# Two-layer encoder on one core: the plain differences of the normalised sequences on GpSimd, the sums that build on them on VectorE

## The chip, the cores and the metric

One core of one Trainium2 chip runs the whole program. The metric is the device time of one execution in microseconds (us); the median of three executions of the kernel before is 2392.59 us.

## The reference, cut to what matters

Two sequences (512 tokens each, with 16 learned tokens in front, 528 in all) go through two layers that share their weights. Layer 0 mixes with latent attention and a gated convolution, layer 1 with grouped-query attention; after each mixer comes a feed-forward part, which is where the change lies:

```python
def swiglu(h, w1, w3, w2):
    return (jax.nn.silu(h @ w1) * (h @ w3)) @ w2
...
        h = h + swiglu(rms_norm(h, ffn_norm_g[l]), ffn_w1[l], ffn_w3[l], ffn_w2[l])
```

The model width is 1024 (eight chunks of 128), the hidden width 2816 (22 chunks of 128, taken as 11 pairs).

## The kernel before, in words

All tensors are f32. Every matrix product is made of three fp32r products of rounded parts: ScalarE rounds an operand to its high part, and VectorE (activations) or GpSimd (weights) subtracts that from the operand for the low part. Activations lie feature-major: 128 features on the partitions, tokens along the free axis, 528 columns per sequence in layer 0 and 512 in layer 1.

The output projection of the mixer and the feed-forward part form one "tail" per layer (`tail_steps`). TensorE walks a list of steps, numbered `e`. Steps 0 to 31 are the output projection, steps 32 to 47 are the first pair of hidden chunks, computed plainly, and from step 48 (`UPS`) on come the ten other pairs. Each step has one weight block of 128x512, and for the first 55 steps block `n` belongs to step `n`. From step 48 on, a 2x2 block product (two halves of the features, two sequences) is formed from seven products instead of eight. For that it needs combinations of the weights, which GpSimd makes (`three_combos`, `fourth_combo`), and combinations of the normalised activations, the four tensors t0 to t3 per feature chunk `j` of 0 to 3:

- t0 = x(j, sequence 1) - x(j, sequence 0)
- t1 = x(j+4, sequence 1) - t0
- t2 = x(j+4, sequence 1) - x(j, sequence 1)
- t3 = x(j+4, sequence 0) - t1

One set of four buffers, `tt`, holds them, so chunk `j` is made (`make_t`), rounded on ScalarE (`round_t`, line 2288) and split on VectorE (`split_t`, line 2539) before chunk `j+1` is begun. The high and low parts go where `x_lo` and `x_hi` lay. The unrounded activations `x_raw` share their memory with `x_hi`, so the rounding of chunk 2 waits until the tensors of chunks 0 to 2 are made, and that of chunk 3 until all are.

The order of work is written out by hand per engine, and each engine takes its instructions strictly in that order:

- VectorE: `make_t(j)` and `split_t(j)` stand ahead of steps 38, 40, 42 and 44. The sums of steps 35, 39, 43 and 47 are drained out of PSUM by line 2610, so the drain of step 43 stands behind `split_t(2)` and the drain of step 47 behind `split_t(3)`.
- ScalarE: the weight block of step `e + 5` is rounded (line 2235) when step `e` is done; `round_t(0)` to `round_t(3)` stand behind the blocks 44, 46, 49 and 51. Its copy of the first sum out of PSUM (`copy_first`, line 2279) stands behind the rounding of the four hidden tensors, which waits for the drain of step 47.
- GpSimd: splits each rounded weight block in turn (line 2239), with the three combinations of the first unit behind block 45 and the fourth (line 2372) ahead of block 51.
- TensorE waits ahead of each step for the split of its weight block, for the drain of whatever was in its PSUM place, and in steps 50, 51, 53 and 54 for the low parts of the t tensors, chunk by chunk. In layer 0 step 48 takes the PSUM place of step 43, and step 50 that of step 47. In both layers step 52 takes the place that `copy_first` empties.

```python
                    if e in (38, 40, 42, 44):
                        make_t((e - 38) // 2)
                        split_t((e - 38) // 2)
...
                            if st.i in (1, 3, 4, 6):
                                pe.wait_ge(t_split, 4 * k + {1: 2, 3: 1, 4: 3, 6: 4}[st.i])
```

Of the kernel before, what the change touches and what calls it, by code (L numbers as in the profile page):

```python
# [11 lines left out]
ALU = mybir.AluOpType  # L12
# [80 lines left out]
def program(nc, x_prompt, x_sample, meta_tokens, mix_norm_g, ffn_norm_g, mla_w_in, mla_q_a_g, mla_kv_a_g,  # L93
# [3 lines left out]
    with ctx:  # L97
# [17 lines left out]
        def sem(name):  # L115
            in_use.append(nc.alloc_semaphore(name=name))
            return in_use[-1]
# [48 lines left out]
        V, A, G, T = nc.vector, nc.scalar, nc.gpsimd, nc.tensor  # L166
# [1939 lines left out]
        def tail_steps(tail, attention, gain_number, squares_after):  # L2106

            layer, name = tail.layer, tail.name
# [6 lines left out]
            gain = gain_cols[:, gain_number * KC:(gain_number + 1) * KC]  # L2115
            (rounded, split, combined, done, drained, act_drained, silued, multiplied, u_rounded, u_split,
             squared, summed, means, rstd_ready, rows, row_ready, scaled, xhat, x_rounded, x_split,
             t_made, t_rounded, t_split, sq_after, sum_after) = (sem(f"{name}_{x}") for x in (
                 "rounded", "split", "combined", "done", "drained", "act_drained", "silued", "multiplied", "u_rounded",
                 "u_split", "squared", "summed", "means", "rstd_ready", "rows", "row_ready", "scaled", "xhat", "x_rounded",  # L2120
                 "x_split", "t_made", "t_rounded", "t_split", "sq_after", "sum_after"))
            a = [[a_bufs[2 * m + s][:, 0:nn] for s in range(SEQS)] for m in range(2)]
            tt = [t[:, 0:nn] for t in t_bufs]
            tt_acc, tt_sq, tt_row = tt[0], tt[1:3], tt[3]
# [21 lines left out]
            def x_of(c, s):  # L2146
                return x_raw[:, c, s * LEN:s * LEN + nn]
# [54 lines left out]
            def combo(kind, unit):  # L2202
                a11, a21, a22, a12 = (raw_at(r) for r in tail.unit_raws[unit])
                return {"S1": c_bufs[0][:, 0:HALF_UNIT], "S2": c_bufs[1][:, 0:HALF_UNIT], "S3": a21, "S4": a12}[kind]
# [49 lines left out]
            def scalar(act):  # L2254
# [26 lines left out]
                def round_t(j):  # L2281
                    if j == 2:

                        act.wait_ge(x_split, 16)
                        act.wait_ge(t_made, 12)
                    for i in range(4):
                        act.wait_ge(t_made, 4 * j + (4 if j == 3 else i + 1))
                        A.activation(t_part(i, j, 0), tt[i], ACT.Copy).then_inc(t_rounded, 1)

                def silu_half(p, i):  # L2290
# [10 lines left out]
                for e, st in enumerate(steps):  # L2301
# [40 lines left out]
                    if squares_after and e >= len(steps) - 16:  # L2342
                        x = e - (len(steps) - 16)
# [8 lines left out]
            def gpsimd(pool):  # L2352
                def arrived(r):
                    pool.wait_ge(loaded[r % RAW], 16 * (r // RAW + 1))

                def three_combos(unit, n):

                    a11, a21, a22, _ = tail.unit_raws[unit]
                    for r in (a11, a21, a22):
                        arrived(r)  # L2360
                    pool.wait_ge(split, n)
                    G.tensor_tensor(combo("S1", unit), raw_at(a21), raw_at(a22), ALU.add).then_inc(combined, 1)
                    pool.wait_ge(combined, 4 * unit + 1)
                    G.tensor_tensor(combo("S2", unit), combo("S1", unit), raw_at(a11), ALU.subtract).then_inc(combined, 1)
                    G.tensor_tensor(combo("S3", unit), raw_at(a11), raw_at(a21), ALU.subtract).then_inc(combined, 1)

                def fourth_combo(unit, n):

                    pool.wait_ge(split, n)
                    pool.wait_ge(combined, 4 * unit + 2)  # L2370
                    _, _, _, a12 = tail.unit_raws[unit]
                    G.tensor_tensor(combo("S4", unit), raw_at(a12), combo("S2", unit), ALU.subtract).then_inc(combined, 1)

                for n, (kind, at) in enumerate(blocks):
                    if n < 4:
                        continue
                    if kind == "S1":
                        fourth_combo(at, n)
                    split_block(pool, n)
                    if n == UPS - 3:  # L2380
                        three_combos(0, n)
                    if n + 1 < len(blocks) and blocks[n + 1][0] == "S2" and n > UPS + 1:
                        three_combos(blocks[n + 1][1], n)

# [106 lines left out]
            def vector(dve):  # L2491
# [30 lines left out]

                def make_t(j):

                    dve.wait_ge(xhat, 16)
                    if j:
                        dve.wait_ge(t_made, 4 * j)
                        dve.wait_ge(t_split, 4 * j)
                    V.tensor_tensor(tt[0], x_of(j, 1), x_of(j, 0), ALU.subtract).then_inc(t_made, 1)
                    dve.wait_ge(t_made, 4 * j + 1)  # L2530
                    V.tensor_tensor(tt[1], x_of(j + 4, 1), tt[0], ALU.subtract).then_inc(t_made, 1)
                    dve.wait_ge(t_made, 4 * j + 2)
                    V.tensor_tensor(tt[2], x_of(j + 4, 1), x_of(j, 1), ALU.subtract).then_inc(t_made, 1)
                    V.tensor_tensor(tt[3], x_of(j + 4, 0), tt[1], ALU.subtract).then_inc(t_made, 1)

                def split_t(j):
                    for i in range(4):
# [16 lines left out]
                for e, st in enumerate(steps):  # L2554
# [40 lines left out]
                    if st.kind in ("out", "down"):  # L2595
# [4 lines left out]
                        if squares_after and e >= len(steps) - 16:  # L2600
                            x = e - (len(steps) - 16)
# [133 lines left out]
```

## Time and profile before

| what | value |
|---|---|
| median of three executions | 2392.59 us (2389.8 to 2394.23) |
| the profiled execution, its own time | 2391.01 us |
| its span in the trace | 2389.2 us |
| TensorE busy | 97% of the span |
| VectorE, GpSimd, ScalarE busy | 53%, 52%, 38% |
| feed-forward start of layer 0 (steps 32 to 52) | about 542 to 613 us |
| the same of layer 1 | about 1684 to 1752 us |

Columns of the rows further down: in a timeline, the start and the duration in us, the engine, the line, the operation, the tensors out<-in, the shape, a count of merged instructions, and in brackets how long the engine had been idle before it and what released it. Two merged instructions on one engine can overlap by a little, since an instruction is issued before the one ahead of it has fully ended.

### The profile page before, as it was taken

The page shows a single profiled execution, that of the slowest core. Times are in us where ns is not written, and L with a number is a line of the kernel's source. Part 1 is how long each engine was busy: PE and PEld are TensorE (multiplying, and loading weights), DVE is VectorE, ACT ScalarE, POOL GpSimd, SP SyncE. Part 2 cuts the span into 40 slices and gives each one's busy share as a digit, 9 for nine tenths or more (in the row PEclk, how much of TensorE's full clock was granted, in tenths as well). Part 3 has the DMA queues.
Part 4 walks back from the last instruction along what each step waited for, and adds up shares of the span by engine and source line. Part 5 has one row for each costly group of instructions (what it writes and reads, how often), then busy time and mean ns, then how long its engine had stood idle before and what let it go on. Part 6 is the DMA issues. An engine that isn't in the chain of part 4 may idle for free. (4 is left out here: it accounts for less than half of the span.)

```text
span 2389.2 us, 37799 instructions
## 1 busy us (share of the span) xinstructions
PE 2314.5 (97%) x14683; PEld 2111.2 (88%) x14683; DVE 1257.0 (53%) x2025; ACT 907.9 (38%) x1927; POOL 1241.6 (52%) x1030
## 2 busy tenths in 40 slices
PE   7999989999999999999998998999999999999998
PEld 7999978999999999999997878888878888888886
DVE  5221467458544444444457468865854444444444
ACT  5124566545222222222225446664532222222222
POOL 1344388545555555555533336664555555555551
PEclk9999999999999999999998999999999999999999
DMA  5131000532111111111102000023211111111111
GB/s 204 45 123 45 22 19 27 172 88 68 50 47 52 50 54 54 54 49 54 45 19 88 27 2 1 1 73 92 80 49 53 48 50 54 53 49 53 54 53 75
DMA packets 186209, 137.20 MB, mean 57 GB/s; under 512 B 7217, under 2 KB 175938, under 8 KB 186034
## 3 DMA queue, kind: packets, MB, share of 16 engines
q1 hardware_dynamic: 185904, 134.71, 18.1%
q8 instruction: 119, 1.95, 0.3%
q14 instruction: 56, 0.46, 0.1%
q10 hardware_dynamic: 130, 0.09, 0.0%
HBM read 121.63 MB, written 12.85 MB: 56 GB/s over the span
## 5 line engine op out<-in xcount | busy, mean ns | idle before, releaser
L2239 POOL TENSOR_TENSOR w_lo<-stage,w_hi 128x512 fp32r<-128x512 f32 x374 | 505.5, 1355 | 618.1 <-ACT w_hi L2235 615.8
L2235 ACT ACTIVATE w_hi<-stage 128x512 fp32r<-128x512 f32 x374 | 233.3, 629 | 565.5 <-PE PS L172 565.2
L2599 DVE TENSOR_TENSOR hT<-hT,PS 128x528 f32<-128x528 f32 (+1 forms) x384 | 266.9, 695 | 313.8 <-PE PS L172 312.5
L170 PE MATMUL PS<-x_hi,w_lo 128*128 128x264 f32 (+2 forms) x1092 | 353.5, 324 | 10.1 <-DVE x_lo L607 5.1
L170 PE MATMUL PS<-s_hi,w_lo 128*128 128x264 f32 (+1 forms) x1104 | 353.4, 320 | 3.1 <-DVE s_lo L2551 3.1
L172 PE MATMUL PS<-s_hi,w_hi 128*128 128x264 f32 (+1 forms) x1104 | 353.8, 320 | 0.0
L171 PE MATMUL PS<-s_lo,w_hi 128*128 128x264 f32 (+1 forms) x1104 | 352.7, 319 | 0.0
L172 PE MATMUL PS<-x_hi,w_hi 128*128 128x264 f32 (+2 forms) x1092 | 351.2, 322 | 0.0
L171 PE MATMUL PS<-x_lo,w_hi 128*128 128x264 f32 (+2 forms) x1092 | 351.1, 322 | 0.0
L170 PE MATMUL PS<-b_hi,w_lo 128*128 128x264 f32 (+1 forms) x864 | 280.0, 324 | 4.3 <-DVE a L2610 4.3
L171 PE MATMUL PS<-b_lo,w_hi 128*128 128x264 f32 (+1 forms) x864 | 279.3, 323 | 0.0
L172 PE MATMUL PS<-b_hi,w_hi 128*128 128x264 f32 (+1 forms) x864 | 277.8, 321 | 0.0
L170 PEld LDWEIGHTS PS<-x_hi,w_lo 128*128 128x128 f32 x1092 | 206.2, 189 | 22.7 <-issue 5.3
L170 PEld LDWEIGHTS PS<-s_hi,w_lo 128*128 128x128 f32 x1104 | 207.5, 188 | 18.7 <-issue 3.7
L171 PEld LDWEIGHTS PS<-s_lo,w_hi 128*128 128x128 f32 x1104 | 207.2, 188 | 16.6
L172 PEld LDWEIGHTS PS<-s_hi,w_hi 128*128 128x128 f32 x1104 | 207.7, 188 | 15.9
L171 PEld LDWEIGHTS PS<-x_lo,w_hi 128*128 128x128 f32 x1092 | 206.1, 189 | 12.3
L172 PEld LDWEIGHTS PS<-x_hi,w_hi 128*128 128x128 f32 x1092 | 206.1, 189 | 11.9
L170 PEld LDWEIGHTS PS<-b_hi,w_lo 128*128 128x128 f32 x864 | 163.8, 190 | 20.4 <-issue 7.9
L172 PEld LDWEIGHTS PS<-b_hi,w_hi 128*128 128x128 f32 x864 | 164.1, 190 | 12.7
L171 PEld LDWEIGHTS PS<-b_lo,w_hi 128*128 128x128 f32 x864 | 163.7, 189 | 12.0
L170 PE MATMUL PS<-x_lo,w_lo 128*128 128x264 f32 (+1 forms) x480 | 154.2, 321 | 1.4 <-POOL w_lo L2239 0.9
(344 smaller groups left out, 4986.7 us busy)
## 6 DMA issues: line engine op xcount, KB each, us to landing
stage<-in_ffn_w SPq DMA_DIRECT2D x280, 256.0 KB, 2.8
stage<-in_even_w_out SPq DMA_DIRECT2D x32, 256.0 KB, 2.5
stage<-in_odd_w_out SPq DMA_DIRECT2D x32, 256.0 KB, 2.5
stage<-in_mla_w_in SPq DMA_DIRECT2D x12, 512.0 KB, 6.3
stage<-in_gqa_w_qkv SPq DMA_DIRECT2D x12, 512.0 KB, 3.6
h_spill<-hT SPq DMA_DIRECT2D x8, 528.0 KB, 5.1
hT<-h_spill SPq DMA_DIRECT2D x8, 528.0 KB, 7.3
conv_hi<-s_hi SPq DMA_DIRECT2D x4, 528.0 KB, 2.7
```

The costliest lines, as they stand in the source:

```text
L170: T.matmul(out, a_lo, b_hi, start=first, stop=False)
L171: T.matmul(out, a_hi, b_lo, start=False, stop=False)
L172: return T.matmul(out, a_hi, b_hi, start=False, stop=last)
L2235: A.activation(ring(w_hi, n), source(n), ACT.Copy).then_inc(rounded, 1)
L2239: G.tensor_tensor(ring(w_lo, n), source(n), ring(w_hi, n).bitcast(F32), ALU.subtract).then_inc(split, 1)
L2599: V.tensor_tensor(o, o, sums(st.slot), ALU.add).then_inc(drained, 1)
```

## The change

The four tensors of a chunk are no longer all made by VectorE. GpSimd makes t0 and t2, the two plain differences (new function `differences`), behind the splits of the weight blocks 43, 45, 47 and 49; in the second case the three combinations of the first unit also stand ahead of it. VectorE makes t1 and t3. A new semaphore, `t_differences`, counts GpSimd's two, and `t_made` now counts VectorE's two. For chunks 1 to 3 GpSimd waits until the chunk before is split, since the buffers are the same. No buffer is added, and nothing else moves.

```diff
--- before.py
+++ after.py
@@ -2115,10 +2115,10 @@
             gain = gain_cols[:, gain_number * KC:(gain_number + 1) * KC]
             (rounded, split, combined, done, drained, act_drained, silued, multiplied, u_rounded, u_split,
              squared, summed, means, rstd_ready, rows, row_ready, scaled, xhat, x_rounded, x_split,
-             t_made, t_rounded, t_split, sq_after, sum_after) = (sem(f"{name}_{x}") for x in (
+             t_made, t_rounded, t_split, sq_after, sum_after, t_differences) = (sem(f"{name}_{x}") for x in (
                  "rounded", "split", "combined", "done", "drained", "act_drained", "silued", "multiplied", "u_rounded",
                  "u_split", "squared", "summed", "means", "rstd_ready", "rows", "row_ready", "scaled", "xhat", "x_rounded",
-                 "x_split", "t_made", "t_rounded", "t_split", "sq_after", "sum_after"))
+                 "x_split", "t_made", "t_rounded", "t_split", "sq_after", "sum_after", "t_differences"))
             a = [[a_bufs[2 * m + s][:, 0:nn] for s in range(SEQS)] for m in range(2)]
             tt = [t[:, 0:nn] for t in t_bufs]
             tt_acc, tt_sq, tt_row = tt[0], tt[1:3], tt[3]
@@ -2282,9 +2282,13 @@
                     if j == 2:
 
                         act.wait_ge(x_split, 16)
-                        act.wait_ge(t_made, 12)
+                        act.wait_ge(t_made, 6)
+                        act.wait_ge(t_differences, 6)
                     for i in range(4):
-                        act.wait_ge(t_made, 4 * j + (4 if j == 3 else i + 1))
+                        if j == 3:
+                            act.wait_ge(t_made, 8)
+                            act.wait_ge(t_differences, 8)
+                        act.wait_ge((t_differences, t_made)[i % 2], 2 * j + i // 2 + 1)
                         A.activation(t_part(i, j, 0), tt[i], ACT.Copy).then_inc(t_rounded, 1)
 
                 def silu_half(p, i):
@@ -2371,6 +2375,15 @@
                     _, _, _, a12 = tail.unit_raws[unit]
                     G.tensor_tensor(combo("S4", unit), raw_at(a12), combo("S2", unit), ALU.subtract).then_inc(combined, 1)
 
+                def differences(j):
+
+                    pool.wait_ge(xhat, 16)
+                    if j:
+                        pool.wait_ge(t_split, 4 * j)
+                        pool.wait_ge(t_made, 2 * j)
+                    G.tensor_tensor(tt[0], x_of(j, 1), x_of(j, 0), ALU.subtract).then_inc(t_differences, 1)
+                    G.tensor_tensor(tt[2], x_of(j + 4, 1), x_of(j, 1), ALU.subtract).then_inc(t_differences, 1)
+
                 for n, (kind, at) in enumerate(blocks):
                     if n < 4:
                         continue
@@ -2379,6 +2392,8 @@
                     split_block(pool, n)
                     if n == UPS - 3:
                         three_combos(0, n)
+                    if n in (43, 45, 47, 49):
+                        differences((n - 43) // 2)
                     if n + 1 < len(blocks) and blocks[n + 1][0] == "S2" and n > UPS + 1:
                         three_combos(blocks[n + 1][1], n)
 
@@ -2522,16 +2537,15 @@
 
                 def make_t(j):
 
-                    dve.wait_ge(xhat, 16)
-                    if j:
-                        dve.wait_ge(t_made, 4 * j)
-                        dve.wait_ge(t_split, 4 * j)
-                    V.tensor_tensor(tt[0], x_of(j, 1), x_of(j, 0), ALU.subtract).then_inc(t_made, 1)
-                    dve.wait_ge(t_made, 4 * j + 1)
-                    V.tensor_tensor(tt[1], x_of(j + 4, 1), tt[0], ALU.subtract).then_inc(t_made, 1)
-                    dve.wait_ge(t_made, 4 * j + 2)
-                    V.tensor_tensor(tt[2], x_of(j + 4, 1), x_of(j, 1), ALU.subtract).then_inc(t_made, 1)
-                    V.tensor_tensor(tt[3], x_of(j + 4, 0), tt[1], ALU.subtract).then_inc(t_made, 1)
+                    for i in range(2):
+                        dve.wait_ge(t_differences, 2 * j + 1)
+                        if j:
+                            dve.wait_ge(t_split, 4 * j)
+                        if i == 0:
+                            V.tensor_tensor(tt[1], x_of(j + 4, 1), tt[0], ALU.subtract).then_inc(t_made, 1)
+                        else:
+                            dve.wait_ge(t_made, 2 * j + 1)
+                            V.tensor_tensor(tt[3], x_of(j + 4, 0), tt[1], ALU.subtract).then_inc(t_made, 1)
 
                 def split_t(j):
                     for i in range(4):
```

In the rows below, `t0_75`, `t1_76`, `t2_77` and `t3_78` are the four buffers, the prefix `t0_` of a semaphore stands for the tail of layer 0, and `c0_79`, `c1_80` are weight combinations.

GpSimd in layer 0, around the weight blocks 43 to 51, before:

```order
L2239 TENSOR_TENSOR w_lo_52<-stage_58,w_hi_51 128x512 [waits t0_rounded] x41
L2362 TENSOR_TENSOR c0_79<-stage_58 128x512 [waits t0_loaded2,t0_split,t0_loaded1,t0_loaded0]
L2364 TENSOR_TENSOR c1_80<-c0_79,stage_58 128x512 [waits t0_combined]
L2365 TENSOR_TENSOR stage_58<-stage_58 128x512
L2239 TENSOR_TENSOR w_lo_52<-stage_58,w_hi_51 128x512 [waits t0_rounded] x4
L2239 TENSOR_TENSOR w_lo_52<-c1_80,w_hi_51 128x512 [waits t0_rounded]
L2372 TENSOR_TENSOR stage_58<-stage_58,c1_80 128x512 [waits t0_combined,t0_split]
L2239 TENSOR_TENSOR w_lo_52<-c0_79,w_hi_51 128x512 [waits t0_rounded]
```

and with the change:

```order
L2239 TENSOR_TENSOR w_lo_52<-stage_58,w_hi_51 128x512 [waits t0_rounded] x2
L2366 TENSOR_TENSOR c0_79<-stage_58 128x512 [waits t0_loaded2,t0_split,t0_loaded1,t0_loaded0]
L2368 TENSOR_TENSOR c1_80<-c0_79,stage_58 128x512 [waits t0_combined]
L2369 TENSOR_TENSOR stage_58<-stage_58 128x512
L2384 TENSOR_TENSOR t0_75<-x_raw_66 128x528 [waits t0_t_made,t0_t_split,t0_xhat]
L2385 TENSOR_TENSOR t2_77<-x_raw_66 128x528
L2239 TENSOR_TENSOR w_lo_52<-stage_58,w_hi_51 128x512 [waits t0_rounded] x2
L2384 TENSOR_TENSOR t0_75<-x_raw_66 128x528 [waits t0_t_made,t0_t_split,t0_xhat]
L2385 TENSOR_TENSOR t2_77<-x_raw_66 128x528
L2239 TENSOR_TENSOR w_lo_52<-stage_58,w_hi_51 128x512 [waits t0_rounded] x2
L2384 TENSOR_TENSOR t0_75<-x_raw_66 128x528 [waits t0_t_made,t0_t_split,t0_xhat]
L2385 TENSOR_TENSOR t2_77<-x_raw_66 128x528
```

Three of the four pairs of differences (L2384, L2385) stand in this piece; each pair waits for the chunk before to be split, and the splits of the weight blocks 46 to 50 now stand behind them.

VectorE in layer 0, from the drain of step 39 through chunk 1, before:

```order
L2610 TENSOR_TENSOR a2_71<-a2_71,PS 128x528 [waits t0_act_drained,t0_done]
L2529 TENSOR_TENSOR t0_75<-x_raw_66 128x528 [waits t0_t_split,t0_t_made,t0_xhat]
L2531 TENSOR_TENSOR t1_76<-x_raw_66,t0_75 128x528 [waits t0_t_made]
L2533 TENSOR_TENSOR t2_77<-x_raw_66 128x528 [waits t0_t_made]
L2534 TENSOR_TENSOR t3_78<-x_raw_66,t1_76 128x528
L2539 TENSOR_TENSOR x_lo_50<-t0_75,x_lo_50 128x528 [waits t0_t_rounded]
L2539 TENSOR_TENSOR x_lo_50<-t1_76,x_lo_50 128x528 [waits t0_t_rounded]
L2539 TENSOR_TENSOR x_lo_50<-t2_77,x_lo_50 128x528 [waits t0_t_rounded]
L2539 TENSOR_TENSOR x_lo_50<-t3_78,x_lo_50 128x528 [waits t0_t_rounded]
```

and with the change:

```order
L2624 TENSOR_TENSOR a2_71<-a2_71,PS 128x528 [waits t0_act_drained,t0_done]
L2545 TENSOR_TENSOR t1_76<-x_raw_66,t0_75 128x528 [waits t0_t_split,t0_t_differences]
L2548 TENSOR_TENSOR t3_78<-x_raw_66,t1_76 128x528 [waits t0_t_made,t0_t_split,t0_t_differences]
L2553 TENSOR_TENSOR x_lo_50<-t0_75,x_lo_50 128x528 [waits t0_t_rounded]
L2553 TENSOR_TENSOR x_lo_50<-t1_76,x_lo_50 128x528 [waits t0_t_rounded]
L2553 TENSOR_TENSOR x_lo_50<-t2_77,x_lo_50 128x528 [waits t0_t_rounded]
L2553 TENSOR_TENSOR x_lo_50<-t3_78,x_lo_50 128x528 [waits t0_t_rounded]
```

Two of four instructions are gone, and the first of the two left waits for GpSimd.

## Rows read from the trace of the kernel before

**Rows 1.** The page, part 1: busy us (share of the span) xinstructions.
```profile
PE 2314.5 (97%) x14683; PEld 2111.2 (88%) x14683; DVE 1257.0 (53%) x2025; ACT 907.9 (38%) x1927; POOL 1241.6 (52%) x1030
```

**Rows 2.** TensorE's waits, 1640 to 1850 us: waited for, total, times, longest.
```profile
PE PS L170 <- DVE x_hi L2539: 4.2, 1, 4.2
PE PS L170 <- POOL w_lo L2239: 0.9, 1, 0.9
```

**Rows 3.** Timeline of TensorE, layer 0: steps 47, 48, 49 and 50.
```profile
591.17 0.28 PE L172 MATMUL PS<-b_hi,w_hi 128*128 128x264 f32 x1
595.77 0.56 PE L170 MATMUL PS<-b_hi,w_lo 128*128 128x264 f32 x1 [4.32 <-DVE a L2610]
...
604.97 0.36 PE L170 MATMUL PS<-x_lo,w_lo 128*128 128x264 f32 x1 [0.57 <-issue]
```

**Rows 4.** Timeline of TensorE, layer 1: steps 50 (two rows) and 52.
```profile
1736.09 0.50 PE L170 MATMUL PS<-x_lo,w_lo 128*128 128x512 f32 x1 [0.86 <-POOL w_lo L2239]
...
1742.61 0.79 PE L170 MATMUL PS<-x_hi,w_lo 128*128 128x512 f32 x1 [4.16 <-DVE x_hi L2539]
...
1748.81 0.39 PE L170 MATMUL PS<-x_lo,w_lo 128*128 128x512 f32 x1
```

**Rows 5.** Busy time by stretch: us, then PE, PEld, DVE, ACT, POOL, granted clock, DMA.
```profile
595.00:600.00 5.00, 4.23 (x19) 4.26 (x20) 4.93 (x5) 0.55 (x2) 4.61 (x3) 0.50 0.00 0
```

**Rows 6.** Timeline of TensorE, 2350 to 2353 us: a short wait.
```profile
2352.05 0.47 PE L170 MATMUL PS<-s_hi,w_lo 128*128 128x512 f32 x1 [1.70 <-DVE s_lo L2551]
2352.36 0.40 PE L171 MATMUL PS<-s_lo,w_hi 128*128 128x512 f32 x1
```

**Rows 7.** Timeline of VectorE, layer 0: chunks 1 to 3 and drains.
```profile
565.41 3.66 DVE L2520 TENSOR_TENSOR b_lo<-x_raw,b_hi 128x528 fp32r<-128x528 f32 x4
...
572.19 0.70 DVE L2534 TENSOR_TENSOR t<-x_raw,t 128x528 f32<-128x528 f32 x1
...
577.00 1.18 DVE L2529 TENSOR_TENSOR t<-x_raw 128x528 f32<-128x528 f32 x1
...
581.54 1.80 DVE L2534 TENSOR_TENSOR t<-x_raw,t 128x528 f32<-128x528 f32 x1
583.26 3.65 DVE L2539 TENSOR_TENSOR x_lo<-t,x_lo 128x528 fp32r<-128x528 f32 x4
...
590.99 0.70 DVE L2534 TENSOR_TENSOR t<-x_raw,t 128x528 f32<-128x528 f32 x1
...
594.93 0.69 DVE L2610 TENSOR_TENSOR a<-a,PS 128x528 f32<-128x528 f32 x1
...
600.28 0.70 DVE L2534 TENSOR_TENSOR t<-x_raw,t 128x528 f32<-128x528 f32 x1
601.69 2.57 DVE L2539 TENSOR_TENSOR x_hi<-t,x_hi 128x528 fp32r<-128x528 f32 x4 [0.71 <-ACT x_hi L2288]
604.17 0.70 DVE L2610 TENSOR_TENSOR a<-a,PS 128x528 f32<-128x528 f32 x1
```

**Rows 8.** Timeline of GpSimd, layer 0.
```profile
565.98 1.29 POOL L2239 TENSOR_TENSOR w_lo<-stage,w_hi 128x512 fp32r<-128x512 f32 x1 [1.06 <-ACT w_hi L2235]
...
575.86 1.75 POOL L2362 TENSOR_TENSOR c<-stage 128x512 f32<-128x512 f32 x1
...
581.00 1.77 POOL L2239 TENSOR_TENSOR w_lo<-stage,w_hi 128x512 fp32r<-128x512 f32 x1
584.62 5.15 POOL L2239 TENSOR_TENSOR w_lo<-stage,w_hi 128x512 fp32r<-128x512 f32 x3 [1.85 <-ACT w_hi L2235]
...
621.83 1.30 POOL L2362 TENSOR_TENSOR c<-stage 128x512 f32<-128x512 f32 x1
```

**Rows 9.** Timeline of ScalarE, layer 1: copy_first.
```profile
1747.52 0.57 ACT L2279 ACTIVATE t<-PS 128x512 f32<-128x512 f32 x1
```

**Rows 10.** Timeline of GpSimd, then VectorE, 1350 to 1355 us.
```profile
1352.03 2.40 POOL L1272 TENSOR_TENSOR w_lo<-stage,w_hi 128x1024 fp32r<-128x1024 f32 x1
...
1352.11 2.61 DVE L697 TENSOR_TENSOR tmp<-wide,rope 128x256 f32<-128x256 f32 x1 [3.36 <-POOL wide L1281]
```

## The prediction, made before the changed kernel had run

> **What bounds the kernel now.** I read the page's busy shares first, then TensorE's waits, then the timelines of the four engines around each wait. TensorE is busy 97% of the span, VectorE 53% and GpSimd 52% [rows 1], so a change on those two costs or gives time only where TensorE waits for them. Around the change it waits at few places. In layer 0 step 48 starts at 595.77, 4.3 us late, because its PSUM place is drained by VectorE's L2610, which stands behind the splits of chunk 2 and starts only at 594.93; step 50 starts at 604.97, right behind the next L2610 (604.17 + 0.70 us) [rows 3, 7]. In layer 1 TensorE waits 0.9 us for the split of block 50 and, inside step 50, 4.2 us for the low part of t1 of chunk 3 [rows 2, 4]. What sets the end here is thus VectorE's chain of make and split, chunk after chunk. There is no slack in it: TensorE already waits for the chain's last drain and last split, so each microsecond by which they move moves TensorE.
>
> After such a wait the granted clock is low: 0.50 from 595 to 600 us, which is the 1.2 GHz level [rows 5]. In layer 1 the 15 matmuls from 1742.61 to 1748.81 take 0.41 us each, while the nine from 1736.09 to 1738.45 take 0.26 us each [rows 4]; the difference makes about 2.3 us. Behind a wait of 1.70 us the next matmul is at its usual 0.40 us [rows 6].
>
> **The prices.** A VectorE subtraction of two SBUF operands takes 0.70 us alone, and four in a row 2.57 us (at 590.99 and 601.69) [rows 7]. GpSimd's takes 1.30 us alone at 512 columns (at 621.83) [rows 8], so by its columns about 1.34 us at 528 (estimate). When both engines do this at once neither keeps its time: VectorE's L2534 at 581.54 takes 1.80 us, GpSimd's beside it, at 581.00, 1.77 us, and the VectorE one ends at 583.34, 0.57 us behind the GpSimd one. I read this as taking turns: about 1.15 us for GpSimd, 0.6 us for VectorE, 1.75 us for the pair. Who goes first when VectorE was released by GpSimd and GpSimd has more to do is shown elsewhere: GpSimd starts its next instruction at 1352.03, VectorE the one it had waited for at 1352.11, and VectorE's, a small 256-column one, takes 2.61 us, until GpSimd's 2.40 us are over [rows 10]. So t1 should come behind t2, not behind t0 only.
>
> **What the change moves.** Eight VectorE subtractions per layer disappear from VectorE's queue (two for each of four chunks) and eight appear on GpSimd. But the chain stays serial: one set of buffers, so t0 of chunk j may start only when chunk j-1 is split, and VectorE then has nothing to do until t0 is there. Per chunk the link was four VectorE instructions; it becomes t0 on GpSimd (1.34), t1 behind t2 (1.75) and t3 behind the weight split that GpSimd has ready (1.75): 4.84 us. TensorE, ScalarE's and SyncE's instructions are the same; ScalarE's rounding waits for t1 and t3 as before, so it moves with them. Loads wait for the splits of six pieces earlier and are due several steps later; I cost them at nothing, the cover being the five steps between a block's rounding and its use.
>
> Layer 0, chunk by chunk:
>
> - Chunk 0. GpSimd's split of block 43 ends at 567.27 [rows 8]. Then t0 and t2 run beside VectorE's group of four splits (565.41 + 3.66 = 569.07) and push its end by two turns of 1.15, to 571.4. t1 comes behind the split of block 44 (1.75) and t3 alone (0.6): 573.75, where t3 had ended at 572.89 [rows 7]. **+0.9 us**.
> - Chunk 1. The combinations started at 575.86 [rows 8]; they now start at 576.8, run alone, 3 x 1.30, and end at 580.75. t0 ends at 582.1, t1 at 583.85, t3, behind the split of block 46, at 585.6, against 581.54 + 1.80 = 583.34. **+2.3 us**, although two VectorE instructions are gone: the combinations had run beside the making (577.00 to 583.34) and now stand ahead of it. The four splits end at 583.26 + 3.65 + 2.3 = 589.2.
> - Chunk 2. 589.2 + 4.84 = 594.1, against 591.69: **+2.4 us** (before, the group of three weight splits from 584.62 on lay beside it [rows 8]). Its splits now meet the split of block 49, about +0.3. The drain of step 43 starts at 594.93 + 2.7 = 597.6, and step 48 at 598.5.
> - Chunk 3. Here the drain lies beside t0: 597.7 + 4.84 = 602.5, against 600.98, only +1.6 us. But its splits, 2.57 us because GpSimd was idle then, now meet the fourth combination and the splits of blocks 51 and 52: two to three turns of 1.15, less what was waited anyway, about +2.5. **+4.1 us**.
>
> The drain of step 47 ends at 604.87 + 4.1 = 609.0. Steps 48 and 49 took 8.63 us (595.77 to 604.97 - 0.57 = 604.40) [rows 3]; from 598.5 they end at 607.1, so the drain decides and step 50 starts **4.1 us** later. For the unknown part, the last splits, the bounds are none of the turns (+1.6) and all three in full (+5.1); I take the value near the upper end, since GpSimd has the work in its queue.
>
> Layer 1 has the same pattern at 512 columns. The split of block 50 has t0, t2 and t1 of chunk 3 ahead of it (1.34 + 1.15 + 0.6) and chunk 2's 2.7 us: 5.8 us later. The splits of blocks 46 to 48 are 2 to 5 us later, behind differences of chunks 1 and 2, and TensorE waits there too. Of chunk 3, t3 is 1.6 us later and the splits of t0 and t1 meet one or two turns: about 3.3 us, so the row at 1742.61 moves to 1745.9. What then counts is step 52: it started 0.72 us after `copy_first` had ended (1747.52 + 0.57 = 1748.09) [rows 4, 9], and `copy_first` is behind the drain of step 47. With that drain 4.1 us later step 52 starts **3.4 us** later. With the clock low from 1745.9 the 6.2 us to step 52 give the same moment, 1752.1.
>
> **The sum**: 4.1 + 3.4 = 7.5 us. The profiled execution took 2391.01 us, so 2398.5 us; it lies 1.6 us under the median of the runs shown, so on the median's footing 2400.1 us, **slower by 0.3%**.
>
> The Trainium skill (GPSIMD Engine Reference, 4.1 Engine selection) also speaks against the change: elementwise work on two inputs belongs on VectorE, GpSimd being about twice as slow. The trace agrees on the factor (1.30 against 0.70), but that factor alone would give a link of 1.34 + 2 x 0.70 = 2.74 us and so the first rival. The same page (8. Key points) says that GpSimd contends with VectorE instructions that have two SBUF inputs, and t1, t3 and the splits are all of that kind; the sum with it is the forecast.
>
> **The rivals.**
>
> - *The turns are not taken where it matters* (faster). If t1 and t3 run at 0.70 us beside GpSimd, a link is 2.74 us instead of 4.8 and more, and it pays from the point where t0 + t1 + t3 is under the old making. Chunk 2 then ends 1.8 us earlier, chunk 3 4.5 us earlier. In layer 0 step 50 starts when steps 48 and 49 are through (594.0 + 8.63 = 602.6, -2.3 us), in layer 1 step 52 about 5.1 us earlier (4.5 of the drain, 0.6 of a clock that stays up): **2385.2 us**. The shared durations speak against it [rows 7, 8]. 8%.
> - *VectorE gets in ahead of t2* (about the same). Each of chunks 1 to 3 is 1.15 us shorter: +0.6 in layer 0, 0 in layer 1, **2393.2 us**. For it: VectorE's request comes within 0.1 us of GpSimd's. Against it: the small instruction that waited 2.4 us [rows 10]. 15%.
> - *The clock falls once more* (slower). The waits of TensorE are longer or more in number, and the low stretch falls on steps that are on the path: 2.3 us more per layer, up to **2404.7 us**. 15%.
>
> That the change does not do what it says can be left out: the order of instructions shows the eight moved ones per layer.
>
> **How the numbers follow.** About 0.2% (4.8 us) is what a measurement of this kernel can tell from no change. The forecast has 62%, of which 8 may come out under +4.8 us. Slower: 54 + 15 = 69%; within: 8 + 15 + 2 (a weak form of the first rival) = 25%; faster: 6%. The range leaves out the first rival and reaches from the second (2393) to the third (2405).
>
> **What would show it.** Right: each GpSimd difference of chunks 1 to 3 starts within 0.1 us of the last split of the chunk before; t1 takes about 1.8 us and starts beside t2; the drain of step 43 starts near 597.6 and that of step 47 near 608.3; step 50 of layer 0 starts near 609.1, step 52 of layer 1 near 1756.3 (1752.2 plus layer 0's 4.1), and steps 46 to 48 of layer 1 wait for weight splits. Wrong: t1 at 0.70 us, a drain of step 47 at 604 or earlier, or a low clock at other places than these.

## The result: 0.37% slower, and the profile after

The changed kernel takes 2401.87 us (median of 7 executions, 2397.94 to 2403.05), the kernel before 2392.03 us in the same comparison; the medians lie 9.8 us apart, and the ratio of the comparison is 1.0037 (95% interval 1.0027 to 1.0046). Measured once more beside the last experiments it took 2402.64 us, ratio 1.0039 (1.0027 to 1.0052). The profiled execution took 2403.05 us, span 2401.3 us, against 2391.01 us before: 12.0 us more. It is the slowest of its seven, and the profiled execution before lies 1.0 us under its median, so the two traces differ by 2.2 us more than the medians do.

TensorE's waits in the changed kernel, layer 0 (480 to 700 us), in the columns of [rows 2]:

```profile
PE PS L170 <- DVE a L2624: 6.6, 1, 6.6
PE PS L170 <- issue: 3.3, 1, 3.3
PE PS L170 <- POOL w_lo L2239: 0.4, 1, 0.4
```

and layer 1 (1640 to 1850 us), where before there were one of 4.2 and one of 0.9 us [rows 2]:

```profile
PE PS L170 <- issue: 4.8, 2, 2.9
PE PS L170 <- POOL w_lo L2239: 2.7, 3, 1.3
PE PS L170 <- DVE x_hi L2553: 1.6, 1, 1.6
```

VectorE's timeline of the changed kernel, chunks 0 to 3 of layer 0, answers to [rows 7]. This execution comes to the change 0.34 us later: the split of block 43 stands at 566.32 where it stood at 565.98 [rows 8]. So 0.34 us is to be taken off each time here before it is compared; "corrected" below means that.

```profile
565.76 5.92 DVE L2535 TENSOR_TENSOR b_lo<-x_raw,b_hi 128x528 fp32r<-128x528 f32 x4
571.61 1.79 DVE L2545 TENSOR_TENSOR t<-x_raw,t 128x528 f32<-128x528 f32 x1
573.50 0.71 DVE L2548 TENSOR_TENSOR t<-x_raw,t 128x528 f32<-128x528 f32 x1
...
582.86 1.83 DVE L2545 TENSOR_TENSOR t<-x_raw,t 128x528 f32<-128x528 f32 x1 [4.46 <-POOL t L2384]
584.83 1.59 DVE L2548 TENSOR_TENSOR t<-x_raw,t 128x528 f32<-128x528 f32 x1
586.34 3.64 DVE L2553 TENSOR_TENSOR x_lo<-t,x_lo 128x528 fp32r<-128x528 f32 x4
591.48 1.81 DVE L2545 TENSOR_TENSOR t<-x_raw,t 128x528 f32<-128x528 f32 x1 [1.51 <-POOL t L2384]
593.43 1.55 DVE L2548 TENSOR_TENSOR t<-x_raw,t 128x528 f32<-128x528 f32 x1
...
598.45 0.69 DVE L2624 TENSOR_TENSOR a<-a,PS 128x528 f32<-128x528 f32 x1
600.00 1.82 DVE L2545 TENSOR_TENSOR t<-x_raw,t 128x528 f32<-128x528 f32 x1 [0.85 <-POOL t L2384]
601.95 1.57 DVE L2548 TENSOR_TENSOR t<-x_raw,t 128x528 f32<-128x528 f32 x1
604.24 5.04 DVE L2553 TENSOR_TENSOR x_hi<-t,x_hi 128x528 fp32r<-128x528 f32 x4 [0.71 <-ACT x_hi L2292]
609.20 0.69 DVE L2624 TENSOR_TENSOR a<-a,PS 128x528 f32<-128x528 f32 x1
```

GpSimd beside it, around chunk 1:

```profile
577.18 1.76 POOL L2366 TENSOR_TENSOR c<-stage 128x512 f32<-128x512 f32 x1
...
581.51 1.31 POOL L2384 TENSOR_TENSOR t<-x_raw 128x528 f32<-128x528 f32 x1
582.78 1.34 POOL L2385 TENSOR_TENSOR t<-x_raw 128x528 f32<-128x528 f32 x1
```

VectorE's four instructions of chunk 1 have become two, and yet it is through later: it idles 4.46, 1.51 and 0.85 us in front of t1, t1 (L2545) then takes 1.8 us each time, because GpSimd's next instruction goes first. In chunk 1 GpSimd's t2 starts at 582.78 and takes 1.34 us, its time alone; t1, issued 0.08 us later, ends at 584.69, 0.57 us behind t2. (In chunk 0 it is the split of block 44 that goes first.) t3 (L2548) takes 1.6 us in chunks 1 to 3, beside a weight split. The last group of splits takes 5.04 us where it took 2.57 [rows 7]. The drain of step 47 starts at 609.20 against 604.17.

TensorE's timeline, steps 48 and 50 of layer 0, step 52 of layer 1, and the first row of the stretch behind the feed-forward in each layer:

```profile
599.29 0.56 PE L170 MATMUL PS<-b_hi,w_lo 128*128 128x264 f32 x1 [6.63 <-DVE a L2624]
...
609.99 0.56 PE L170 MATMUL PS<-x_lo,w_lo 128*128 128x264 f32 x1 [3.34 <-issue]
610.34 0.42 PE L171 MATMUL PS<-x_lo,w_hi 128*128 128x264 f32 x1
...
1250.57 0.36 PE L170 MATMUL PS<-s_hi,w_lo 128*128 128x264 f32 x1 [1.45 <-DVE s_lo L2565]
...
1760.66 0.47 PE L170 MATMUL PS<-x_lo,w_lo 128*128 128x512 f32 x1 [2.93 <-issue]
...
2364.07 0.47 PE L170 MATMUL PS<-s_hi,w_lo 128*128 128x512 f32 x1 [1.70 <-DVE s_lo L2565]
```

and the granted clock behind steps 48 and 50, in the columns of [rows 5]:

```profile
595.00:600.00 5.00, 0.71 (x3) 0.74 (x4) 3.41 (x6) 3.77 (x7) 2.44 (x3) 0.53 0.18 52
600.00:605.00 5.00, 5.00 (x35) 5.00 (x34) 4.16 (x3) 1.44 (x3) 4.92 (x4) 0.79 0.00 0
...
610.00:615.00 5.00, 5.00 (x23) 5.00 (x24) 3.27 (x5) 4.06 (x8) 2.24 (x2) 0.50 0.03 11
```

Where the 12 us came from, corrected: step 48 is 3.2 us later than in [rows 3], step 50 4.7 us. The row at 1250.57 stood at 1242.99, so layer 0 costs 7.2 us, 2.5 more than step 50 shows: behind its wait of 3.34 us the clock is at 0.50, the 1.2 GHz level, and 23 matmuls fall into the 5 us from 610 to 615, each 0.42 us long, where the kernel before had the clock at full and its matmuls took 0.28 us. Layer 1's mixer changes the delay twice: from 7.2 to 6.5 us by 1285 us, which was not followed up, and back to 7.5 us at 1452. There TensorE waits for the same thing as before and just as long, but in this execution the matmuls from 1452 to about 1455 us run at the low level (0.41 us for one of 256 columns, 0.28 before). Before, and then with the change:

```profile
1445.16 0.66 PE L1869 MATMUL PS<-ident,stage 128*128 128x128 f32 x4 [1.82 <-DVE w_lo L1956]
```

```profile
1452.04 1.11 PE L1869 MATMUL PS<-ident,stage 128*128 128x128 f32 x4 [1.84 <-DVE w_lo L1956]
```

When the changed kernel was measured once more, these matmuls ran at the high level. Layer 1's feed-forward adds 4.2 us up to the row at 2364.07, before 2352.05 [rows 6]. 7.2 + 0.3 + 4.2 = 11.7.

### The profile page after: what moved, and what is told of

Read it like the earlier page. It is cut to its first block and busy times, and to the rows that moved or that the text cites. A ratio compares the mean times of both kernels' runs of the same rounds, so it can differ in the third digit from the quotient of the medians.

```text
span 2401.3 us, 37823 instructions
## 1 busy us (share of the span) xinstructions
PE 2317.5 (97%) x14683; PEld 2113.1 (88%) x14683; DVE 1254.0 (52%) x2009; ACT 907.3 (38%) x1927; POOL 1263.4 (53%) x1046
## 5 line engine op out<-in xcount | busy, mean ns | idle before, releaser
L2239 POOL TENSOR_TENSOR w_lo<-stage,w_hi 128x512 fp32r<-128x512 f32 x374 | 505.5, 1355 | 612.1 <-ACT w_hi L2235 606.3
L172 PEld LDWEIGHTS PS<-x_hi,w_hi 128*128 128x128 f32 x1092 | 206.5, 189 | 11.7
```

The source lines that it names most:

```text
L172: return T.matmul(out, a_hi, b_hi, start=False, stop=last)
L2239: G.tensor_tensor(ring(w_lo, n), source(n), ring(w_hi, n).bitcast(F32), ALU.subtract).then_inc(split, 1)
```

## The experiments

Eleven kernels, the changed one once more among them. Of each trace the time of one event (GpSimd's split of block 43) was laid on that of the kernel before, as above, and shifts are given after that correction, which leaves out what differs ahead of the change. Ratios are to the kernel before in the same comparison.

**One difference alone.** GpSimd makes t0 only (VectorE t1, t2, t3), or t2 only:

```diff
 def differences(j):
     ...
     G.tensor_tensor(tt[0], x_of(j, 1), x_of(j, 0), ALU.subtract).then_inc(t_differences, 1)
-    G.tensor_tensor(tt[2], x_of(j + 4, 1), x_of(j, 1), ALU.subtract).then_inc(t_differences, 1)
```

t0 alone:

> GpSimd makes only t0 of each chunk, VectorE t1, t2 and t3. If turns between the two engines set the time: the link t0, t1, t2, t3 holds 1.3 us of GpSimd and one or two turns of 1.75 us with the weight splits that follow t0 on GpSimd, so 4.3 to 5.4 us, about as long as with the change; t1 still takes 1.7 to 1.8 us, now behind a weight split in place of t2; 2399 to 2403 us. If only the hand-over of t0 and t2 in one piece counts (t1 held up by t2 alone): t1 takes 0.7 us, chunks 1 to 3 are each 1 us shorter, 2395 to 2397 us.

t2 alone:

> GpSimd makes only t2, which nothing else is built on; VectorE starts each chunk at once with t0, then t1 and t3. If the serial hand-over (VectorE idle until GpSimd has made t0, and the combinations standing ahead of it) is most of the loss: VectorE's chain is within about 0.5 us per chunk of that before, the drain of step 47 is 1 to 2 us later than before in place of 4.7, and the kernel takes 2394 to 2397 us. If the loss is that GpSimd's queue holds more work between its weight splits (any instruction added there costs its 1.3 us on TensorE's waits): half of the loss with half of the work, about 2397 us, and TensorE waits for weight splits in layer 1 as with the change. If turns alone are the price, a turn less on VectorE (0.6) for one more of GpSimd (1.15): about +0.5 us per chunk, 2393 to 2396 us.

Measured: t0 alone 2397.95 us, ratio 1.0025 (1.0015 to 1.0035), between the two ranges that were expected; t2 alone 2393.58 us, 1.0007 (0.9998 to 1.0016), no difference that can be told. Chunk 2 on VectorE with t0 alone, and then with t2 alone:

```profile
592.06 1.78 DVE L2545 TENSOR_TENSOR t<-x_raw,t 128x528 f32<-128x528 f32 x1 [1.51 <-POOL t L2387]
...
609.30 0.69 DVE L2624 TENSOR_TENSOR a<-a,PS 128x528 f32<-128x528 f32 x1
```

```profile
589.31 1.72 DVE L2547 TENSOR_TENSOR t<-x_raw,t 128x528 f32<-128x528 f32 x1
...
605.23 0.69 DVE L2625 TENSOR_TENSOR a<-a,PS 128x528 f32<-128x528 f32 x1
```

The drain of step 47 is 3.1 us later with t0 alone (offset 2.0) and 0.6 us with t2 alone (offset 0.5), 4.7 with both. With t2 alone that is under every expectation (1 to 2 us, or 0.5 us per chunk). With t0 alone t1 takes 1.78 us here too, though what stands behind t0 is now a weight split: the instruction that GpSimd releases on VectorE ends after whatever GpSimd takes next. The dear half is t0, the head of the serial chain.

**The combinations behind the differences.** The forecast said that chunk 1 loses because the combinations now stand ahead of t0.

```diff
-                    if n == UPS - 3:
-                        three_combos(0, n)
                     if n in (43, 45, 47, 49):
                         differences((n - 43) // 2)
+                    if n == UPS - 3:
+                        three_combos(0, n)
```

> The changed kernel with the three weight combinations behind the differences of chunk 1, not ahead. If the combinations standing ahead of t0 are a term (VectorE idle 4.5 us before t1 of chunk 1): that idle goes to about 1.5 us, t3 of chunk 1 ends about 3 us earlier, the split of block 46 is about as late as with the change or a little later, the drain of step 47 2 to 3 us earlier, and the kernel takes 2395 to 2399 us. If what counts is the number of GpSimd instructions in the stretch, wherever they stand: no difference from the changed kernel, 2401 us.

Measured 2403.93 us, 1.0050 (1.0037 to 1.0063): no gain. VectorE, chunk 1, in times as recorded (the offset is 0.48 us here, 0.34 us in the changed kernel):

```profile
579.41 1.84 DVE L2545 TENSOR_TENSOR t<-x_raw,t 128x528 f32<-128x528 f32 x1 [0.88 <-POOL t L2384]
581.37 1.59 DVE L2548 TENSOR_TENSOR t<-x_raw,t 128x528 f32<-128x528 f32 x1
582.88 6.91 DVE L2553 TENSOR_TENSOR x_lo<-t,x_lo 128x528 fp32r<-128x528 f32 x4
```

t3 ends at 582.96 instead of 586.42, and the four splits end at 589.79 instead of 589.98. The 3.5 us gained by the order are lost again in the splits, which take 6.91 instead of 3.64 us beside the three combinations. The drain of step 47 is 0.3 us earlier than in the changed kernel, where 2 to 3 us were expected if the order counted. For this pair of orders, what stands in the stretch counts and not its order.

**Extra GpSimd work without any hand-over.** So there are two readings of the loss: VectorE waits for GpSimd's hand-over (the link), or the two engines get at the SBUF (the on-chip memory in which both have their operands) one at a time, so that slower instructions stretch the whole. Here VectorE keeps all its work as before, and GpSimd gets eight subtractions per layer whose result nobody reads, at the places of the differences:

```diff
                     if n == UPS - 3:
                         three_combos(0, n)
+                    if n in (43, 45, 47, 49):
+                        for m in range(2):
+                            pool.wait_ge(extra, n - 43 + m)
+                            G.tensor_tensor(spare_cols[:, :], h_of(m, 0)[:, 0:480], h_of(m + 2, 0)[:, 0:480], ALU.subtract).then_inc(extra, 1)
```

> The kernel before, with eight more subtractions of 480 columns on GpSimd per layer, two each behind the weight splits of blocks 43, 45, 47 and 49, whose result nobody reads and on which nobody waits. If one engine at a time gets at the operands (about 1.1 us for each GpSimd instruction, 0.6 us for each of VectorE's): the eight put up to 8.6 us into VectorE's chain, less where it would have waited for ScalarE anyway; the drain of step 47 comes 5 to 8 us later than before, more than with the change (4.7), and the kernel takes 2400 to 2410 us. If the change lost by the hand-over (VectorE waits for a result of GpSimd): no hand-over here, VectorE's chain moves by under 1 us and only weight splits are later; 2392 to 2395 us.

Measured 2406.23 us, 1.0054 (1.0041 to 1.0067). VectorE:

```profile
585.89 6.74 DVE L2545 TENSOR_TENSOR x_lo<-t,x_lo 128x528 fp32r<-128x528 f32 x4
...
602.71 0.69 DVE L2616 TENSOR_TENSOR a<-a,PS 128x528 f32<-128x528 f32 x1
...
611.78 0.70 DVE L2616 TENSOR_TENSOR a<-a,PS 128x528 f32<-128x528 f32 x1
```

and GpSimd beside the drain at 602.71:

```profile
602.72 1.27 POOL L2241 TENSOR_TENSOR w_lo<-c,w_hi 128x512 fp32r<-128x512 f32 x1 [2.35 <-ACT w_hi L2237]
```

VectorE never waits for GpSimd, and the drain of step 47, at 611.78, is 7.0 us late (611.78 - 0.64 - 604.17). Eight instructions on data that VectorE does not touch, in another engine's queue, delay it by 0.9 us each. The hand-over is not needed for a loss.

With shares of 0.62 us for a VectorE instruction on two SBUF operands and 1.15 us for a GpSimd one (estimate: the group of four at 2.57, less 0.70, over three; and 1.77 - 0.62), the stretch from 565.4 to the start of the drain of step 47 adds up before to 36 x 0.62 + 13 x 1.15 + 2 drains x 0.62 = 38.5 us, measured 38.8, and after (eight moved, and one weight split more that falls into it) to 28 x 0.62 + 22 x 1.15 + 1.2 = 43.9 us, measured 43.4. A moved instruction costs 0.53 us net, eight of them 4.2 and the split 1.15, together 5.4 us beside a drain that is 4.7 us later. The account is rough: it has no term for VectorE's waits. The two halves do not come out of that sum (3.1 us for t0 and 0.6 for t2, where it gives 2.1 each); why was not tried further.

**t0 of chunks 1 and 3 made ahead**, in a buffer of its own, behind t2 of the chunk before, so that VectorE does not wait for it:

```diff
-                    G.tensor_tensor(tt[0], x_of(j, 1), x_of(j, 0), ALU.subtract).then_inc(t_differences, 1)
+                    if j % 2 == 0:
+                        G.tensor_tensor(tt[0], x_of(j, 1), x_of(j, 0), ALU.subtract).then_inc(t_differences, 1)
...
+                    if j % 2 == 0:
+                        G.tensor_tensor(t0_odd, halves(x_of(j + 1, 1)), halves(x_of(j + 1, 0)), ALU.subtract).then_inc(t_differences, 1)
```

> The changed kernel with a buffer of its own for t0 of chunks 1 and 3, which GpSimd makes right behind t2 of the chunk before, while VectorE still splits that chunk: for these two chunks VectorE need not wait for t0. If one engine at a time gets at the operands: the t0 that is made ahead takes its 1.15 us from the splits beside it instead, the drain of step 47 comes at most 1 us earlier, 2399 to 2402 us. If waiting for the hand-over is the loss: chunks 1 and 3 each lose 1.3 to 1.5 us per layer, the drain of step 47 comes 2.5 to 3 us earlier, and the low clock behind step 50 goes too; 2394 to 2397 us.

Measured 2399.46 us, 1.0029 (1.0020 to 1.0038); VectorE, end of chunk 2 and chunk 3:

```profile
596.89 3.86 DVE L2569 TENSOR_TENSOR x_hi<-t,x_hi 128x528 fp32r<-128x528 f32 x4 [0.76 <-ACT x_hi L2300]
...
601.28 1.50 DVE L2556 TENSOR_TENSOR t<-x_raw,pair 128x528 f32<-128x528 f32 x1
...
610.17 0.69 DVE L2639 TENSOR_TENSOR a<-a,PS 128x528 f32<-128x528 f32 x1
```

In these two chunks the idle time in front of t1 is gone, but the splits beside the early t0 take 3.86 instead of 2.79 us; the drain is 1.0 us earlier than in the changed kernel (offset 2.35). TensorE's wait at step 50 is 1.5 us now, no low clock follows it (1.00 from 610 to 615 us), and layer 0 ends 3.6 us late instead of 7.2.

How the 4.7 us divide is not settled by one run. Two of the three hand-overs taken away gave 1.0 us. The run with extra work gives another estimate: its 7.0 us, less eight VectorE subtractions of 0.62, plus 0.8 us since its subtractions have 480 columns and not 528, make 2.8 us without any hand-over, and leave 1.9 us for the hand-overs and the one weight split more. So the shared access is the larger part, and waiting for the hand-over some 1 to 2 us (estimate).

**The drains ahead of the chunk's work.** If the two drains set the time, it helps to let them pass. In the kernel before, chunk 2 was moved behind the drain of step 43, and the splits of chunk 3 behind that of step 47:

```diff
-                    if e in (38, 40, 42, 44):
+                    if e in (38, 40):
                         make_t((e - 38) // 2)
                         split_t((e - 38) // 2)
+                    if e == 44:
+                        make_t(2)
+                        split_t(2)
+                        make_t(3)
+                    if e == UPS:
+                        split_t(3)
```

> The kernel before, but the drain of step 43 stands ahead of the making of chunk 2 and the drain of step 47 between the making and the splitting of chunk 3. If TensorE waits in layer 0 for these drains, which stand behind splits they do not need: step 48 starts at 591.4 with no wait, step 50 about 3 us earlier than 604.97, after which the clock may be low for a while (up to 2.3 us back); layer 1 about the same, since it waits for t1 of chunk 3 there; 2389 to 2392 us against 2392. If TensorE waits for the chain itself and the drains only mark its end: step 50 waits for the splits in place of the drain, no gain, 2392 us.

the same edit in the changed kernel:

> The changed kernel with the drain of step 43 ahead of the making of chunk 2 and the drain of step 47 between the making and the splitting of chunk 3. If both effects stand apart: step 48 of layer 0 is no longer held by a drain but by the split of its weight block, about 594.5, step 50 starts near 604 in place of 609.7, its wait for t1 of chunk 3 ends near 607, and layer 1 is as with the change (5 us lost); 2396 to 2399 us. If the drains only mark the end of the chain: 2401 us.

and, in the kernel before, with the making of chunk 3 behind the drain as well:

> The kernel before, with the drain of step 43 ahead of the making of chunk 2 and the drain of step 47 ahead of the making of chunk 3. Step 50 of layer 0 may start about as soon as step 49 is through, near 598, and then waits inside for t1 of chunk 3, to about 603.5. If that is the bound that is left: 0.5 to 2 us less than with the drain behind the making of chunk 3, 2388.5 to 2391 us. If the low clock takes it back: 2390 to 2391 us.

Measured: 2390.47 us, 0.9995 (0.9986 to 1.0004); 2396.74 us, 1.0018 (1.0009 to 1.0027), the changed kernel having 1.0037; 2391.26 us, 0.9992 (0.9983 to 1.0001). TensorE in the first and in the third; the upper row of each is the first of step 49, for step 48 runs on behind step 47 without a wait:

```profile
596.83 0.36 PE L170 MATMUL PS<-b_hi,w_lo 128*128 128x264 f32 x1 [0.31 <-ACT a L2332]
603.86 0.56 PE L170 MATMUL PS<-x_lo,w_lo 128*128 128x264 f32 x1 [3.88 <-issue]
```

```profile
594.39 0.36 PE L170 MATMUL PS<-b_hi,w_lo 128*128 128x264 f32 x1 [0.31 <-ACT a L2332]
602.82 0.59 PE L170 MATMUL PS<-x_hi,w_lo 128*128 128x264 f32 x1 [4.18 <-DVE x_hi L2539]
```

The wait at step 48 is gone, but a wait of about 4 us stays, at step 50 or inside it, since the chain behind it has not become shorter. In the first kernel step 50 starts 3.3 us earlier and layer 0 ends only 1.0 us earlier: the low clock behind the wait takes 2.3 us back. Against the kernel before neither differs clearly; in the changed kernel the edit wins back half the loss, with step 50 starting at 603.96 (604 expected) and a wait of 3.2 us ahead of it.

**The low clock by itself.** In the changed kernel TensorE gets 20 matmuls, whose result nobody reads, ahead of the wait for the drain in step 50 of layer 0:

```diff
+                    if L0 and e == UPS + 2:
+                        for _ in range(20):
+                            T.matmul(PS[:, 6, 0:HALF], ring(w_hi, st.block)[:, 0:P], bh(0, 0, 0)[:, 0:HALF],
+                                     start=True, stop=True)
```

> The changed kernel with 20 matmuls of 264 columns, whose result nobody reads, in layer 0 while TensorE waits for the drain of step 47 ahead of step 50. They fill about 2.4 us of a wait of 3.3 us. If the low clock behind that wait is a term of its own (2.5 us between step 50 and the end of the feed-forward part of layer 0): step 50 starts at the same time, its matmuls follow each other at the high level, and the kernel is about 2.5 us faster than the changed one. If the low clock was hidden by later waits or comes anyway: no difference from the changed kernel.

the changed kernel unaltered, beside it:

> The changed kernel once more, beside the two others on the same chip, so that they can be compared with it. With the time it had before: 2400 to 2403 us, of which 4.7 us from the drain of step 47 in layer 0, about 2.5 us from the low clock behind step 50, 4 to 5 us in layer 1, and part of a microsecond given back in the attention stage between.

Measured 2400.94 us, 1.0036 (1.0023 to 1.0048), beside 2402.64 us unaltered: no difference that the intervals tell. Step 50 and the clock behind it in the kernel with the 20 matmuls:

```profile
609.91 0.39 PE L170 MATMUL PS<-x_lo,w_lo 128*128 128x264 f32 x1 [0.28 <-DVE a L2628]
```

```profile
610.00:615.00 5.00, 5.00 (x41) 5.00 (x42) 3.69 (x6) 4.06 (x8) 2.27 (x2) 1.00 0.04 11
...
1745.00:1750.00 5.00, 3.50 (x9) 2.52 (x9) 4.17 (x4) 2.71 (x5) 4.92 (x4) 0.69 0.00 0
1755.00:1760.00 5.00, 2.88 (x7) 2.33 (x8) 3.44 (x6) 3.69 (x7) 3.58 (x3) 0.72 0.02 4
```

The local effect is as expected: the clock stays at full, and layer 0 ends 4.7 us late instead of 6.2 (unaltered, this comparison) or 7.2 (first comparison), so the low stretch costs 1.5 to 2.5 us. The profiled executions, 2400.98 and 2401.06 us, show nothing of it, since here the feed-forward start of layer 1 fell to the low level twice and cost 5.6 us; the unaltered one has one such stretch there, and 4.0 us. Whether that is chance or follows from the shift was not settled.

**Both together, in the kernel before.** The drains as in the third kernel above, and matmuls whose result nobody reads inside the wait that remains, in both layers:

```diff
                             if st.i in (1, 3, 4, 6):
+                                if st.i == 1 and k == 3:
+                                    n = HALF if L0 else SEQ
+                                    for _ in range(28 if L0 else 14):
+                                        T.matmul(PS[:, 6, 0:n], wh[:, 0, :], bh(0, 0, 0)[:, 0:n], start=True, stop=True)
                                 pe.wait_ge(t_split, 4 * k + {1: 2, 3: 1, 4: 3, 6: 4}[st.i])
```

> The kernel before with the drains of steps 43 and 47 moved as in the run with both ahead of their chunks, and in step 50 of both layers, ahead of the wait for t1 of chunk 3, 28 matmuls of 264 columns (layer 0) and 14 of 512 columns (layer 1) whose result nobody reads. If the low clock gives back what the earlier drains gain: about 2.3 us less in layer 0 than with the drains moved alone; in layer 1 at most 0.7 us, since step 52 then waits for the copy of the first sum; 2387 to 2389.5 us, 0.15 to 0.25% under the kernel before. If not: as with the drains alone, 2391 us.

Measured 2388.28 us, 0.9982 (0.9973 to 0.9991): the fastest kernel of this study, ahead of both. Its TensorE behind the wait, and its granted clock:

```profile
604.62 0.39 PE L170 MATMUL PS<-x_hi,w_lo 128*128 128x264 f32 x1 [0.84 <-DVE x_hi L2543]
```

```profile
600.00:605.00 5.00, 4.16 (x35) 3.96 (x34) 4.25 (x6) 2.44 (x5) 1.34 (x1) 1.00 0.00 0
605.00:610.00 5.00, 5.00 (x44) 5.00 (x43) 4.91 (x6) 4.00 (x8) 3.50 (x3) 1.00 0.19 56
```

By the same marks layer 0 ends 2.9 us earlier than before and the whole 4.6 us earlier. Without these matmuls layer 0 ended 0.5 us earlier, and the windows from 600 to 610 us had a clock of 0.65 and 0.66. In layer 1 the clock stays at full as well, and its feed-forward part gives 1.7 us; without the matmuls it gave 1.1 us. The ratios of the two kernels have intervals that overlap; what the matmuls add is shown by the traces, that the whole beats the kernel before by the ratio.

## Why the prediction was right, and where it was not

The forecast was 2400.1 us and slower by 0.3%; measured were 2401.87 us and 0.37%. Step by step, times corrected:

- **Who goes first, and at what price: right.** t1 came behind t2 (in chunk 0 behind the split of block 44) and took 1.79 to 1.83 us in all four chunks (forecast 1.75); t3 took 0.71 us in chunk 0 and 1.55 to 1.59 us beside a weight split in the others. The link is what the forecast said, and so both faster rivals (no turns, or VectorE ahead of t2) fell. GpSimd's first difference starts 0.13 us behind the last split of the chunk before in chunks 2 and 3; the 0.1 us that the forecast named for chunk 1 too does not fit its own sum, which puts the combinations between, and it was 3.7 us there.
- **Layer 0 up to step 50: right in size.** The drain of step 43 starts at 598.1 (597.6 forecast), that of step 47 at 608.9 (608.3), step 50 at 609.65 (609.1). The 0.5 us more came in at chunk 1, where the first combination took 1.76 us beside VectorE's last split and not 1.30 us alone. The last splits, the least sure term, were forecast at 2.57 + 2.5 and took 5.04 us.
- **The reason given for chunk 1: wrong.** "The combinations had run beside the making and now stand ahead of it" names a matter of order. With the order turned round the chain ended at the same moment. The number was right because the work on the shared access is the same either way.
- **The clock: the third rival came true in layer 0.** The failed step is "steps 48 and 49 took 8.63 us". They took 7.36 (609.99 - 3.34 - 599.29): the clock was at 0.53 from 595 to 600 us, while TensorE still waited, and at 0.79 from 600 to 605, so less of the low stretch fell on these steps than before, where it had covered the work from 595.77 on [rows 5]. So TensorE waited 3.34 us for the drain, not 2.0 as the forecast's 607.1 and 609.1 made it. That gained nothing, the drain being what decides, and the longer wait was followed by a second low stretch: 2.5 us more in the profiled execution. The forecast had put this at 15% beside the sum, not in it, and had named "a low clock at other places than these" as a sign of being wrong: that sign came. In layer 1's feed-forward part the low stretch of before was replaced by another, not joined by one.
- **Layer 1: 3.4 us forecast, 4.2 measured** (4.0 at the start of step 52, which stands at 1760.3 where 1756.3 was forecast; the rest of that is layer 0's). The drain of step 47 moved by 4.6 us against the start of the stretch (1743.68 to 1756.15, less the 7.85 us that the stretch starts later), where 4.1 were forecast: chunk 1 again. The waits for weight splits were as named: three of 2.7 us together (steps 46, 47 and 50), and one of 1.9 us at step 48 that the profile calls "issue" and that ends with the split of block 48, with 1.6 us instead of 4.2 for the splits of chunk 3.
- **Not in the forecast:** the mixer of layer 1 gave back 0.7 us and took 1.0, the latter by the low stretch from 1452 us.

Against the two profiled executions the sum was 4.2 us short (11.7 to 7.5): the low stretch 2.5, step 50 0.6, layer 1's feed-forward 0.8, its mixer 0.3. Against the medians (8.9 to 9.9 us) it was 1.4 to 2.4 us short. That the total came so near is in part luck: two low stretches, 2.5 and 1.0 us in the trace, were not in the sum, and the medians lie 2.2 us nearer to each other than the traces.

## What to carry to other kernels

When VectorE and GpSimd both work on SBUF operands, count the work of the two together in the stretch that bounds the end: a subtraction moved to GpSimd frees 0.6 us and takes 1.15 there, more if a chain then waits for it (t0) and less if nothing does (t2), and an idle-looking GpSimd (52% busy) is no free resource. First try to let the instruction for which TensorE waits pass the others on its queue, and look at the clock behind the wait that is left, which can take back what the new order gave; matmuls issued into that wait kept it up.

## What was not expected of the hardware

- Two SBUF operands are what the sharing hangs on: the subtraction at 602.71 in the kernel with extra GpSimd work, which has one operand in PSUM, took 0.69 us, and GpSimd's beside it, at 602.72, 1.27 us, each its time alone. Two SBUF ones beside each other for their whole length took 1.5 to 1.8 us both.
- A wait of 3.34 or 3.88 us was followed by the 1.2 GHz level; one of 1.50 us (step 50, with t0 made ahead) was not. The length of the wait alone does not tell: in layer 1 one of 1.84 us (1452.04, above) was followed by the low level, one of 2.93 us (1760.66, above) was not, and in the kernel with the 20 matmuls one of 2.94 us in the same place was (clock 0.72 from 1755 to 1760 us). The changed kernel's times scatter by 5.1 us and those of the kernel before by 4.4; that these stretches make a part of it was not measured.
